# The mixer's short convolution: one ScalarE product and two VectorE multiply-adds in place of three ScalarE products and two GpSimd sums

**Profile.** One profiled execution on the slowest core, in us unless ns is written; L12 is line 12 of the kernel. 1 busy time (PEld: TensorE's weight loads), 2 busy tenths in 40 slices (PEclk: granted clock), 3 DMA queues, 4 the chain that ended last, 5 costly groups with the idle time before them and its releaser, 6 DMA issues.

```text
span 2078.0 us, 34116 instructions; the slowest of 8 cores (2064.2 to 2078.0 us)
## 1 busy us (share of the span) xinstructions
PE 1954.0 (94%) x10334; PEld 911.9 (44%) x10334; DVE 1065.3 (51%) x1890; ACT 802.1 (39%) x1636; POOL 574.8 (28%) x1036
## 2 busy tenths in 40 slices
PE   4789989888897999999999999999999999999998
PEld 2334444344343444444445454444444444444443
DVE  5756757666564665155245425515525534543542
ACT  3445444454452554044134314404413422432441
POOL 5566865866655511011001001101101100100100
PEclk9999999999998999999999999999999999999999
DMA  9765765866748885166136316515613723632521
GB/s 179 171 183 129 166 134 119 171 137 152 162 107 144 268 261 191 41 148 208 61 112 192 103 47 188 185 41 144 211 61 122 213 82 103 204 120 74 174 88 42
DMA packets 136949, 292.98 MB, mean 141 GB/s; under 512 B 72072, under 2 KB 73936, under 8 KB 134976
## 3 DMA queue, kind: packets, MB, share of 16 engines
q1 hardware_dynamic: 133056, 258.29, 41.9%
q0 software_dynamic: 3712, 32.51, 10.3%
HBM read 264.79 MB, written 67.84 MB: 160 GB/s over the span
## 4 chain that ended last, share of the span: by engine, by line
PE 82%; DMA 4%; DVE 4%; POOL 4%; issue 3%; SPq 1%; ACT 1%; DVEq 0%; POOLq 0%; ACTq 0%
PE GA L583 15%; PE RR L583 14%; PE GB L583 13%; PE GB L598 11%; PE RR L598 5%; PE GA L598 5%; PE GA L541 3%; PE GB L541 3%; PE GA L536 3%; PE GB L536 2%; DMA h_d<-fh 2%; PE GB L553 2%; PE GA L553 1%; DMA slab<-w_in 1%; POOL qrot L1243 1%
## 5 line engine op out<-in xcount | busy, mean ns | idle before, releaser
L944 DVE SCALAR_TENSOR_TENSOR yc<-tmp,cvec,yc 128x512 f32<-128x512 f32 x256 | 192.3, 751 | 345.5 <-ACT yc L1171 345.5
L583 PE MATMUL GA<-hT,slab 128*128 128x512 bf16 x1408 | 322.6, 381 | 2.1 <-DVE kT L912 2.1
L583 PE MATMUL RR<-hT,slab 128*128 128x512 bf16 x1408 | 320.0, 379 | 0.0
L583 PE MATMUL GB<-hT,slab 128*128 128x512 bf16 x1280 | 290.9, 379 | 0.0
L1336 POOL COPY tmp<-halo_f 128x2 f32<-128x2 f32 x256 | 51.5, 201 | 625.1 <-DVE yc L948 625.1
L583 PEld LDWEIGHTS GA<-hT,slab 128*128 128x128 bf16 x1408 | 136.6, 98 | 165.3 <-issue 6.0
L583 PEld LDWEIGHTS RR<-hT,slab 128*128 128x128 bf16 x1408 | 136.0, 98 | 161.0
L948 DVE SCALAR_TENSOR_TENSOR yc<-tmp,cvec,yc 128x512 f32<-128x512 f32 x256 | 192.1, 751 | 0.8
L583 PEld LDWEIGHTS GB<-hT,slab 128*128 128x128 bf16 x1280 | 123.7, 98 | 146.3
L896 DVE TENSOR_SCALAR st_y<-st_y 128x1 f32<-128x1 f32 (+1 forms) x33 | 5.1, 153 | 341.8 <-ACT junk L1151 341.8
L1137 ACT ACTIVATE qrot<-yc 128x512 bf16<-128x512 f32 x256 | 161.2, 630 | 16.9 <-DVE yc L948 16.8
(11 more groups left out here) (358 smaller groups left out, 3107.1 us busy)
## 6 DMA issues: line engine op xcount, KB each, us to landing
slab<-wug_d SPq DMA_DIRECT2D x256, 512.0 KB, 3.9
xr<-xp SPq DMA_DIRECT2D x32, 512.0 KB, 9.3
x_d<-xr SPq DMA_DIRECT2D x32, 512.0 KB, 4.8
wug_d<-w_ug POOLq DMA_DIRECT2D x32, 512.0 KB, 6.3
xr<-x_d SPq DMA_DIRECT2D x32, 512.0 KB, 5.2
yp<-xr SPq DMA_DIRECT2D x32, 512.0 KB, 2.8
xa<-xp SPq DMA_DIRECT2D x30, 512.0 KB, 5.5
h_d<-fh SPq DMA_DIRECT2D x32, 256.0 KB, 4.2
```

The lines of the kernel that those rows point to most:

```text
L583: x = e.matmul(pair[:, u * 512:(u + 1) * 512], lhsT=wugv[:, q % NWUG, u, k, :], rhs=hT[:, t % 2, :, k, :], start=(k == 0), stop=(k == 7))
L944: e.scalar_tensor_tensor(out=a, in0=up[:, 1:513], scalar=fwc(c, 1), in1=a, op0=ALU.mult, op1=ALU.add).then_inc(s_a1, 1)
```

**Timings so far.**

| | before |
|---|---|
| median of 3 runs | 2077.97 us (2077.5 to 2079.54) |
| profiled execution | 2079.57 us, span of its slowest core 2078.0 us |
| spans of the 8 cores | 2064.2 to 2078.0 us |
| TensorE busy | 1954.0 us (94%) |
| VectorE busy | 1065.3 us (51%) |
| ScalarE busy | 802.1 us (39%) |
| GpSimd busy | 574.8 us (28%) |
| chain that ended last | TensorE 82%, DMA 4%, VectorE 4%, GpSimd 4%, issue 3% |

**Computes.**

```python
h = rms_norm(x, pre_mix_w)
p = h @ w_in                      # q, k, v, g | bg, cg, hc : 512 columns each
o = retention_chunkwise(rot(q), rot(k), v)          # 4 heads of 128
o = head_rms_norm(o) * silu(g)
def causal_dwconv(x, buf, w):     # w: (3, C), buf: the two rows before
    xp = concatenate([buf, x], axis=1)
    y = sum(xp[:, i:i + L] * w[i] for i in range(3))
    return y, xp[:, L:]
yc, _ = causal_dwconv(cg * hc, c_conv, conv_w)
yc = bg * yc
x = x + rms_norm(concat([o, yc]) @ w_out, post_mix_w)
# then the ConvFFN on the new x: up, gate, a second dwconv3, gelu, down
```

**Patch.** VectorE takes over the second and third tap, each as one multiply-add on yc in place; ScalarE keeps the first product, and the temporary conv_t is no longer written. GpSimd keeps only the copy of the two halo rows, which now waits for the finished yc and signals s_zh. The step's place in each engine's list stays the same; on VectorE the two multiply-adds come ahead of the other jobs of the step, Pm and ret_b among them.

```diff
# VectorE, in extras(t, n)
+                if n in YAD:
+                    j = YAD.index(n)
+                    w = 4 * t + j
+                    e.wait_ge(s_cv, w + 1)
+                    e.scalar_tensor_tensor(out=yc[:, j % 2, :], in0=z[:, j, 1:513], scalar=cwc(j, 1), in1=yc[:, j % 2, :], op0=ALU.mult, op1=ALU.add).then_inc(s_y1, 1)
+                    e.wait_ge(s_y1, w + 1)
+                    e.scalar_tensor_tensor(out=yc[:, j % 2, :], in0=z[:, j, 0:512], scalar=cwc(j, 0), in1=yc[:, j % 2, :], op0=ALU.mult, op1=ALU.add).then_inc(s_yc, 1)
                 if n in PMS:
# VectorE, steps b
                         e.wait_ge(s_yc, 4 * t + i + 1)
+                        e.wait_ge(s_zh, 4 * t + i + 1)
                         e.tensor_tensor(out=mixc(i), in0=bank, in1=yc[:, i % 2, :], op=ALU.mult).then_inc(s_mix, 1)
# ScalarE, steps CPR
-                    e.activation(out=yc[:, j % 2, :], in_=z[:, j, 2:514], func=AF.Identity, scale=cwc(j, 2))
-                    e.activation(out=conv_t[:, 0, :], in_=z[:, j, 1:513], func=AF.Identity, scale=cwc(j, 1))
-                    e.activation(out=conv_t[:, 1, :], in_=z[:, j, 0:512], func=AF.Identity, scale=cwc(j, 0)).then_inc(s_cv, 1)
+                    e.activation(out=yc[:, j % 2, :], in_=z[:, j, 2:514], func=AF.Identity, scale=cwc(j, 2)).then_inc(s_cv, 1)
# GpSimd, steps YAD
-                    w = 4 * t + j
-                    e.wait_ge(s_cv, w + 1)
-                    e.tensor_tensor(out=yc[:, j % 2, :], in0=yc[:, j % 2, :], in1=conv_t[:, 0, :], op=ALU.add).then_inc(s_y1, 1)
-                    e.tensor_copy(out=(z[:, j, 0:2] if t < NT - 1 else zfin[:, j, :]), in_=z[:, j, 512:514])
-                    e.wait_ge(s_y1, w + 1)
-                    e.tensor_tensor(out=yc[:, j % 2, :], in0=yc[:, j % 2, :], in1=conv_t[:, 1, :], op=ALU.add).then_inc(s_yc, 1)
+                    e.wait_ge(s_yc, 4 * t + j + 1)
+                    e.tensor_copy(out=(z[:, j, 0:2] if t < NT - 1 else zfin[:, j, :]), in_=z[:, j, 512:514]).then_inc(s_zh, 1)
```

More of the change, by code:

```diff
@@ L320, in build_program @@
         s_v = sem("s_v"); s_th = sem("s_th"); s_hc = sem("s_hc"); s_trc = sem("s_trc"); s_rsq = sem("s_rsq"); s_rpw = sem("s_rpw")
-        s_cv = sem("s_cv"); s_y1 = sem("s_y1"); s_yc = sem("s_yc"); s_qr = sem("s_qr"); s_kte = sem("s_kte")
+        s_cv = sem("s_cv"); s_y1 = sem("s_y1"); s_zh = sem("s_zh"); s_yc = sem("s_yc"); s_qr = sem("s_qr"); s_kte = sem("s_kte")
         s_up = sem("s_up"); s_gt = sem("s_gt"); s_cu = sem("s_cu"); s_ca = sem("s_ca"); s_hi = sem("s_hi"); s_ho = sem("s_ho")
```

**Effect.** Run time went up by 1.6%.

The kernel with the change takes 2109.95 to 2113.82 us where the kernel before takes 2077.5 to 2079.54: a ratio of 1.016 (95% interval 1.014 to 1.018), some 33 us slower. (Two further executions of the change, 2217.75 and 2452.79 us, in which the cores of one die were granted a lower clock of 0.81 to 0.93 against 0.98, are left aside.) The forecast was 2097 us, and the range given ended at 2110.

The account below looks back on a forecast made before the run. TensorE, nearly back to back, was held by short waits for VectorE's Pm and ret_b. Delays of 3.3 us a tile, at most 26 us in eight, partly swallowed at boundaries, gave +19 us: 2097 us, range 2074 to 2110.

Parts of the forecast that it names:

- Step 20: In each tile VectorE waits for ScalarE's product, then runs two multiply-adds before Pm; TensorE stands about 1.9 us longer.
- Step 24: In each tile two multiply-adds push ret_b back by 1.5 us; TensorE, already waiting for it, loses 1.4 us.
- Steps 13 and 17: In each tile the multiply-adds here find slack, since the matmuls that follow come two slots later.
- The waits at tile boundaries should swallow some of it: Between tiles, waits for stores and GpSimd absorb part of the at most 26 us, leaving +19 us.
- The strongest way to the other side: GpSimd, rid of its sums, shortens tile boundaries by 1.5 us each; VectorE's work fits gaps: 2066 us; faster 0.15.

**Why the direction was right and the size too small.**

**The main cause.** The mixer is 8 tiles of 36 steps, each a list that every engine walks. VectorE runs its list in order, and the change put two multiply-adds of 0.75 us ahead of two results that TensorE takes up next: the masked scores Pm at step 20 and the normed retention rows ret_b at step 24. TensorE waits 15.8 us longer for the first and 9.7 us longer for the second, summed over eight tiles; matmuls at a lower granted clock add 3.5 behind the first wait and 2.1 behind the second. Together that is 31.1 us, and TensorE's end of the mixer moved by 31.0 (mean of the 8 cores; the two profiled executions differ by 30.4, from 2079.57 to 2109.95). With the same work moved behind Pm and ret_b the kernel took 2079.18 us against 2077.28 for the kernel before (ratio 1.0013, interval 0.9994 to 1.0031), where the change stood at 1.016. The Trainium skill, "PSUM — Partial Sum Buffer", section "Engine vs sequencer instructions", says that VectorE's queue is strict FIFO; the trace agrees: the scores were done at about 437.8 us and Pm began at 440.81, behind the two multiply-adds.

**Step 20, predicted to make TensorE stand 1.9 us longer in each tile: right.** Mean of the tiles but the first: 2.08 us. The mechanism came as forecast: VectorE waits 0.42 us for ScalarE's one product, then runs 1.5 us, then makes Pm. With only this pair moved behind Pm and ret_b the kernel took 2089.97 us, some 20 us less than the change.

**Step 24, where ret_b was to come 1.4 us later in each tile: right, a little high.** It came to 1.17 us. The pair takes 1.5, but before the change ret_b had stood about a quarter of a microsecond behind its gate product gs anyway (gs done at 431.78, ret_b from 432.02), and the pair fills that gap.

**Steps 13 and 17, where the other two pairs stand, predicted to have slack: right.** TensorE's steps 13 to 20 grew by 0.7 us in all eight tiles together, 0.5 with the pairs of steps 20 and 24 moved back.

**"The waits at tile boundaries should swallow some of it": wrong; this is the step that failed.** The prediction added the two waits to 26 us, which was right (25.5 measured), and took 7 off for the boundaries, without a row that showed it. Steps 0 to 12, which hold the boundary, gave back 1.4 us in eight tiles with the change, and 2.6 in the kernel with both pairs moved back, where there was no delay to swallow: core by core the change gave back 1.3 us less than that kernel (standard error 1.4). Nothing near 7 us was swallowed. TensorE does stand there for a long time, but its wait has no slack against the tile before it, as the chain of waits at one boundary shows (start us, us, what). Kernel before:

```profile
456.90 1.74 PE GB L536 x8
...
461.33 1.29 DVE fh L655
462.68 7.51 SPq L1394
470.28 5.70 DMA h_d<-fh
...
483.96 0.58 PE PX L389 x4
484.55 3.41 PE GA L536 x8
```

and with the change:

```profile
477.67 1.74 PE GB L536 x8
...
482.11 1.28 DVE fh L655
483.45 11.66 DMA h_d<-fh
...
504.48 0.59 PE PX L389 x4
```

The chain runs from the old tile's last norm (fh) through the store of its rows to the new tile's k rows. All of it begins when the old tile's projection is done, so it starts 20.8 us later and ends 20.5 us later (483.96 to 504.48). With Pm made four times over at step 20 of the kernel before, another cause of a like delay, the kernel took 2101.83 and 2103.29 us, and the boundaries again gave back no more (1.9 us) than without a delay.

**Left out of the sum, the second term that failed: the clock.** In one tile, behind the wait at step 21 eight matmuls took 3.25 us in place of 1.89, in a stretch granted 0.58 of full speed, where the stretch ahead of the wait had 1.00. That did not follow every such wait: over all cores and tiles it was so in 25 of 64 cases, against 5 of 64 in the kernel before (from the first to the eighth weight load over 2.0 us, where the others take 1.35). It came to 3.5 us in all, and behind the wait for ret_b at step 25 to 2.1 more, which went to 0.0 with both pairs moved back. The prediction put these 5.6 us at nothing, though the boundary in the trace before shows the same: behind the long wait there the first eight matmuls took 3.41 us (the last row of the first chain above), and from 484.5 to 488.0 us the granted clock was 0.50.

**The strongest way to the other side, a relieved GpSimd that shortens the boundaries (2066 us): did not come.** GpSimd was busy for 80 us less and ScalarE for 39 less, and with the delays undone the time is that of before. Both had idle time: in 85 us of the mixer before, ScalarE was busy for 39.6 and GpSimd for 55.1. What TensorE awaits of GpSimd at the boundaries, the scaled k rows kte, came no sooner: it waited 42.0 us for them before, 42.5 with the change, and 41.8 with both pairs moved back.

**What to carry to other kernels.**

When work moves to an in-order engine, its price is set by what stands behind it in that engine's list: here 64 added multiply-adds, 52 us of work, cost some 33 us, and nothing that could be measured once two of the four pairs of each tile stood behind the results that TensorE needed. Put such work at the end of the step, behind the results that TensorE takes up next, and ahead of its own reader only. And before a delay is discounted against a later wait, follow that wait's chain back: if it starts from the delayed work itself, it shifts whole and swallows nothing; a wait whose releaser is pushed back less than TensorE, like that for ret_b one step behind a late Pm (with Pm made four times over at step 23 of the kernel before, which took 2092.91 us), does give back: 4.3 of 18.6 us. And a wait of about 2 us ahead of dense matmuls can cost more than itself: here slower matmuls behind the waits added 5.6 us to 25.5.

**What was not expected of the hardware.**

VectorE was busy only 27 us longer (1065.3 to 1092.4 us) for 52 us of new work. Most of the difference is one other operation, the copy of the retention state to bf16, which ran beside GpSimd's sums and fell from 30.7 to 14.1 us in all. Its durations (min/median/max ns), before and after:

```profile
L758 DVE CAST S_bf<-S x32: 427/1212/1516, 83.5 to 704.5; 128x512 bf16<-128x512 f32 x32
```

```profile
L765 DVE CAST S_bf<-S x32: 427/428/514, 83.4 to 735.9; 128x512 bf16<-128x512 f32 x32
```

The timeline before shows the slow case inside a sum on GpSimd:

```profile
417.22 1.26 POOL L1295 TENSOR_TENSOR yc<-yc,fh 128x512 f32<-128x512 f32 x1
...
417.56 1.21 DVE L758 CAST S_bf<-S 128x512 bf16<-128x512 f32 x1
```

Without the sums the median falls from 1212 to 428 ns. The Trainium skill, "Advanced Engine Details and Errata", section "VectorE Performance Modes", says that VectorE's second SBUF port is shared with GpSimd, so that GpSimd's instructions and VectorE's two-port modes block each other; the trace agrees, with the copy taking 1.21 us beside the sum and 0.43 without one, though it does not show which mode the copy ran in. It bought no time here: with the sums gone and the pairs out of TensorE's way, the kernel ran as before.
